# Two sets of mLSTM head buffers, the next head's projections issued during a head's scan

## The diff under test

Queries, keys, transposed keys, values and output gates of an mLSTM head get two buffers each; the transposed keys become bf16. The prologue of a head becomes a generator, which is run two steps a round beside the previous head's scan. It uses `proj_gen`, which takes one PSUM bank (`PBIG.t[2]`) where `proj128` took three in turn. The forward direction's state product leaves that bank for `PN`, which the backward direction uses too. The two state updates move ahead in the scan's order, and the background rate of the delta heads goes from three steps a round to two.

```diff
@@ run_multi, delta heads
-                for _ in range(3):
+                for _ in range(2):
                     if bg[0] is not None:
                         try:
                             next(bg[0])
@@ mLSTM heads
-    QB = fw.sbs("qb", [128, NT], BF16)
+    QBs = [fw.sbs("qb%d" % i, [128, NT], BF16) for i in range(2)]
...
-    KTB = fw.sbs("ktb", [128, NTILE, 128], F32)
+    KTBs = [fw.sbs("ktb%d" % i, [128, NTILE, 128], BF16) for i in range(2)]
...
-    for hb in range(4):
-        proj128(4128 + hb * 128, evac_q)
-        proj128(4640 + hb * 128, evac_k)
+    def b_prologue(hb):
+        b = hb % 2
+        QB, KBB, KTB, VE, OG = QBs[b], KBBs[b], KTBs[b], VEs[b], OGs[b]
...
+        yield from proj_gen(4128 + hb * 128, ev_q)
+        yield from proj_gen(4640 + hb * 128, ev_k)
         for j in range(2):
-            proj128(5152 + hb * 256 + j * 128, evac_v(j))
-            proj128(6176 + hb * 256 + j * 128, evac_o(j))
+            yield from proj_gen(5152 + hb * 256 + j * 128, ev_v(j))
+            yield from proj_gen(6176 + hb * 256 + j * 128, ev_o(j))
         for t in range(NTILE):
...
             cp('act', KTB[:, t, :], ps[:], [ps], [KTB])
+            yield
             for j in range(2):
...
                 cp('dve', VE[:, t, j * 128:(j + 1) * 128], ps[:], [ps], [VE])
+                yield
+
+    def run_bgB(gens, bgl):
+        gens = list(gens)
+        while gens:
+            for g in list(gens):
+                try:
+                    next(g)
+                except StopIteration:
+                    gens.remove(g)
+            for _ in range(2):
+                if bgl[0] is not None:
+                    try:
+                        next(bgl[0])
+                    except StopIteration:
+                        bgl[0] = None
+
+    run_rr([b_prologue(0)])
+    for hb in range(4):
...
+        bgB = [b_prologue(hb + 1) if hb + 1 < 4 else None]
@@ b_scan
-                dc = PBIG.t[2] if d == 0 else PN
+                dc = PN
                 mm(dc[:, 0:257], kp[po:po + 64, :], VE[po:po + 64, t, 0:257], True, True, [kp, VE], [dc])
+                stt('dve', Cb[:, 0:257], C[:, 0:257], EG[:, t, c, 16 + col:17 + col], dc[:, 0:257],
+                    ALU.mult, ALU.add, [C, EG, dc], [Cb])
+                stt('dve', C[:, 0:257], C[:, 0:257], EG[:, t, c, 16 + col:17 + col], dc[:, 0:257],
+                    ALU.mult, ALU.add, [C, EG, dc], [C])
                 yield
                 tm = TMB[d].get()
...
-                stt('dve', Cb[:, 0:257], C[:, 0:257], EG[:, t, c, 16 + col:17 + col], dc[:, 0:257],
-                    ALU.mult, ALU.add, [C, EG, dc], [Cb])
-                stt('dve', C[:, 0:257], C[:, 0:257], EG[:, t, c, 16 + col:17 + col], dc[:, 0:257],
-                    ALU.mult, ALU.add, [C, EG, dc], [C])
@@ scan of a head
-        run_rr([b_pre(0, 0), b_pre(0, 1)])
+        run_bgB([b_pre(0, 0), b_pre(0, 1)], bgB)
         for s in range(NTILE):
             gens = [b_scan(s, 0), b_scan(s, 1)]
             if s + 1 < NTILE:
                 gens += [b_pre(s + 1, 0), b_pre(s + 1, 1)]
-            run_rr(gens)
+            run_bgB(gens, bgB)
+        if bgB[0] is not None:
+            run_rr([bgB[0]])
```

More of the change, by code:

```diff
@@ L1046, in build @@
     fw.scope_begin()
-    QB = fw.sbs("qb", [128, NT], BF16)
+    QBs = [fw.sbs("qb%d" % i, [128, NT], BF16) for i in range(2)]
     KBF = fw.sbs("kbf", [128, NT], F32)
-    KBB = fw.sbs("kbb", [128, NT], BF16)
+    KBBs = [fw.sbs("kbb%d" % i, [128, NT], BF16) for i in range(2)]
     VBR = fw.sbs("vbr", [128, 2, NT], F32)
-    OG = fw.sbs("og", [128, 2, NT], F32)
-    KTB = fw.sbs("ktb", [128, NTILE, 128], F32)
-    VE = fw.sbs("ve", [128, NTILE, 264], BF16)
-    memset('pool', VE[:, :, 256:257], 1.0, [VE])
+    OGs = [fw.sbs("og%d" % i, [128, 2, NT], F32) for i in range(2)]
+    KTBs = [fw.sbs("ktb%d" % i, [128, NTILE, 128], BF16) for i in range(2)]
+    VEs = [fw.sbs("ve%d" % i, [128, NTILE, 264], BF16) for i in range(2)]
+    for _ve in VEs:
+        memset('pool', _ve[:, :, 256:257], 1.0, [_ve])
     HB = [fw.sbs("hb%d" % i, [128, NTILE, 256], F32) for i in range(2)]
@@ L1063, in build, with ev_q, ev_k, ev_v @@
     CNb = [fw.sbs("cnb%d" % i, [128, 264], BF16) for i in range(2)]
[L1065 to L1080, removed]
-    for hb in range(4):
-        proj128(4128 + hb * 128, evac_q)
-        proj128(4640 + hb * 128, evac_k)
+    def b_prologue(hb):
+        b = hb % 2
+        QB, KBB, KTB, VE, OG = QBs[b], KBBs[b], KTBs[b], VEs[b], OGs[b]
+        def ev_q(pb, tb):
+            act(QB[:, tb * 512:(tb + 1) * 512], pb[:], AF.Copy, [pb], [QB], scale=float(128 ** -0.5))
+        def ev_k(pb, tb):
+            cp('dve', KBF[:, tb * 512:(tb + 1) * 512], pb[:], [pb], [KBF])
+            cp('act', KBB[:, tb * 512:(tb + 1) * 512], pb[:], [pb], [KBB])
+        def ev_v(j):
+            def f(pb, tb):
+                cp('dve' if tb else 'act', VBR[:, j, tb * 512:(tb + 1) * 512], pb[:], [pb], [VBR])
+            return f
+        def ev_o(j):
+            def f(pb, tb):
+                act(OG[:, j, tb * 512:(tb + 1) * 512], pb[:], AF.Sigmoid, [pb], [OG])
+            return f
+        yield from proj_gen(4128 + hb * 128, ev_q)
+        yield from proj_gen(4640 + hb * 128, ev_k)
         for j in range(2):
-            proj128(5152 + hb * 256 + j * 128, evac_v(j))
-            proj128(6176 + hb * 256 + j * 128, evac_o(j))
+            yield from proj_gen(5152 + hb * 256 + j * 128, ev_v(j))
+            yield from proj_gen(6176 + hb * 256 + j * 128, ev_o(j))
         for t in range(NTILE):
@@ L1096, in build @@
                 cp('dve', VE[:, t, j * 128:(j + 1) * 128], ps[:], [ps], [VE])
+                yield
[15 more added lines that the diff above has]
+    for hb in range(4):
+        QB, KBB, KTB, VE, OG = QBs[hb % 2], KBBs[hb % 2], KTBs[hb % 2], VEs[hb % 2], OGs[hb % 2]
+        bgB = [b_prologue(hb + 1) if hb + 1 < 4 else None]
         def b_pre(s, d):
```

## The program it belongs to

```python
qk = jnp.einsum('bnhik,bnhjk->bnhij', qc, kc)
def step(carry, xs):                      # one chunk of 64 tokens
    ...
    num = iw[..., None] * jnp.einsum('bhck,bhkv->bhcv', q_i, c) + jnp.einsum('bhij,bhjv->bhiv', dw, v_i)
    den = iw * jnp.einsum('bhck,bhk->bhc', q_i, n) + jnp.sum(dw, axis=-1)
    h = num / jnp.maximum(jnp.abs(den), jnp.exp(-m_t))[..., None]
    ...
    c = dec[..., None, None] * c + jnp.einsum('bhck,bhcv->bhkv', ks, v_i)
    n = dec[..., None] * n + jnp.sum(ks, axis=-2)
```

## Baseline

| | us |
|---|---|
| time, median of 2 runs | 4830.03 (4825.09 to 4834.98) |
| the profiled execution's time | 4804.02 |
| its span on the slowest core | 4802.5 |
| TensorE matmul busy (12393 instructions) | 2904.5 (60%) |
| DVE busy | 1505.7 (31%) |
| ACT busy | 1207.8 (25%) |
| GpSimd busy | 1074.6 (22%) |

### Its profile

One profiled execution on the slowest core, in us unless ns is written; L12 is line 12 of the kernel. 1 busy time (PEld: TensorE's weight loads), 2 busy tenths in 40 slices (PEclk: granted clock), 3 DMA queues, 4 the chain that ended last, 5 costly groups with the idle time before them and its releaser, 6 DMA issues.

```text
span 4802.5 us, 50506 instructions; the slowest of 8 cores (4739.3 to 4802.5 us)
## 1 busy us (share of the span) xinstructions
PE 2904.5 (60%) x12393; PEld 1489.3 (31%) x12393; DVE 1505.7 (31%) x4970; ACT 1207.8 (25%) x3608; POOL 1074.6 (22%) x1733
## 2 busy tenths in 40 slices
PE   2445555565555555565564565448788855688885
PEld 1332332333333333333431122113333322233332
DVE  1023353443434353535525543331110033211002
ACT  4022343343433333434413332221100010211001
POOL 0302212222222222221121101102223311133230
PEclk9656756565655656575575667768888977789896
DMA  4902503223132314140052223437889945589893
GB/s 99 124 2 26 56 17 44 29 29 47 26 51 26 45 25 52 23 54 12 18 66 29 28 26 33 68 62 93 103 105 111 112 91 88 71 105 112 106 117 70
DMA packets 592758, 288.22 MB, mean 60 GB/s; under 512 B 147567, under 2 KB 589114, under 8 KB 589402
## 3 DMA queue, kind: packets, MB, share of 16 engines
q0 software_dynamic: 528144, 231.37, 41.1%
q1 hardware_dynamic: 64330, 53.62, 4.3%
HBM read 499.28 MB, written 16.92 MB: 107 GB/s over the span
## 4 chain that ended last, share of the span: by engine, by line
PE 38%; DMA 21%; DVE 13%; ACT 10%; issue 10%; POOL 6%; DVEq 1%; ACTq 0%; SPq 0%; POOLq 0%
PE pbig L358 27%; DMA wb<-w 9%; PE pbank L358 7%; DMA wb<-w_ada 5%; POOL wb L156 4%; DMA wb<-w_in 3%; PE pbank L361 2%; ACT ug L339 2%; DVE sab L350 1%; DMA bc<-scr_fm 1%; DVE cnb L350 1%; DVE ch L342 1%; PE pnorm L358 1%; DVE ug L342 1%; DVEq L199 1%
## 5 line engine op out<-in xcount | busy, mean ns | idle before, releaser
L358 PE MATMUL pbank<-ch,ch 128*128 128x128 f32 x1792 | 447.2, 401 | 275.6 <-DVE ch L355 97.1
L156 POOL DMA_DIRECT2D wb<-w x512 | 380.6, 763 | 1038.8 <-PE pbig L358 1030.3
L358 PE MATMUL pbig<-h,wb 128*128 128x512 bf16 x2048 | 506.2, 413 | 153.7 <-DMA wb<-w 119.2
L358 PE MATMUL pbig<-hT,wb 128*128 128x512 bf16 x1792 | 483.6, 430 | 114.0 <-DMA wb<-w_in 74.3
L358 PE MATMUL pbig<-rt,wb 128*128 128x512 bf16 x2048 | 494.8, 406 | 76.6 <-DMA wb<-w 74.3
L358 PEld LDWEIGHTS pbank<-ch,ch 128*128 128x128 f32 x1792 | 388.8, 303 | 338.0 <-issue 333.9
L358 PEld LDWEIGHTS pbig<-h,wb 128*128 128x128 bf16 x2048 | 211.9, 105 | 448.0 <-issue 248.7
L358 PEld LDWEIGHTS pbig<-rt,wb 128*128 128x128 bf16 x2048 | 209.4, 103 | 359.6 <-issue 154.9
L358 PEld LDWEIGHTS pbig<-hT,wb 128*128 128x128 bf16 x1792 | 185.3, 108 | 379.6 <-issue 237.9
L358 PE MATMUL pbig<-wb,sT 128*1 128x256 bf16 x768 | 160.9, 389 | 203.8 <-DMA wb<-w_ada 203.4
L354 ACT ACTIVATE ch<-pbank 128x128 fp32r<-128x128 f32 x640 | 160.9, 275 | 463.1 <-PE pbank L358 196.3
(11 more groups left out here) (229 smaller groups left out, 4008.2 us busy)
## 6 DMA issues: line engine op xcount, KB each, us to landing
wb<-w POOLq DMA_DIRECT2D x512, 256.0 KB, 6.3
wb<-w_ada POOLq DMA_DIRECT2D x192, 256.0 KB, 7.5
wb<-w_in POOLq DMA_DIRECT2D x224, 128.0 KB, 4.0
bc<-scr_fm SPq DMA_DIRECT2D x256, 64.0 KB, 4.3
wb<-w_out POOLq DMA_DIRECT2D x64, 256.0 KB, 6.3
xs<-xin SPq DMA_DIRECT2D x8, 1024.0 KB, 5.6
xy<-xin SPq DMA_DIRECT2D x8, 1024.0 KB, 4.8
y<-xy SPq DMA_DIRECT2D x8, 1024.0 KB, 4.0
```

The lines of the kernel that those rows point to most:

```text
L156: o = Op(q, lambda e: e.dma_start(out=out, in_=in_, **kw), is_dma=True)
L358: return fw.op('pe', lambda e: e.matmul(out, lhsT, rhs, start=start, stop=stop), r=r, w=w)
```

## Timing with the edit

Run time went down by 1.8%.

The changed kernel took 4729.66 us (median of 11 runs) against 4826.4 us for the kernel before (10 runs): ratio 0.982, 95% interval 0.977 to 0.986. That is 88 us less at 4826 us, with 66 to 110 us inside the interval. Some executions run slower, with one die at a lower clock; ratios, intervals and the differences worked out from them leave these out, the medians do not.

The account below looks back on a forecast made before the run. In the mLSTM stage, TensorE was taken as the only engine shared by two phases, scan and projections. Sum: 4830 - 15 (mLSTM heads) - 50 (delta heads) = 4765 us, range 4670 to 4840.

Parts of the forecast that it names:

- the delta part: Delta heads: background rate falling from three steps to two was to save 50 us.
- the mLSTM part: mLSTM stage: running three of four prologues under a scan was to give net -15 us.
- About 7 us in each of 7 heads: Delta heads: spreading background evenly and softening weight waits was to save about 7 us in each of 7 heads.
- At most 3 x 54 us: mLSTM stage: three prologues of projections and transposes moved under a scan, at most 162 us, little of it kept.
- 10 us kept in each of three heads: mLSTM heads: of the work moved under scans, a saving of 10 us was to remain in each of three heads.
- up to 22 us a head: mLSTM scan: state products and updates of both directions one after the other in one bank, 1.4 us a chunk, 16 chunks.
- a slower clock: mLSTM projections: at clock 0.83 instead of 1.0 the 192 matmuls were to cost 54 us, not 45.
- evacuation waits: mLSTM projections: one PSUM bank instead of three was to add waits for evacuation; no size given.
- The turns in TensorE's queue: mLSTM stage: all matmuls stay on one in-order queue, so little of the hidden work should be kept; no separate size.
- The first prologue and the last scan: mLSTM stage: these two were to give back 15 us together.
- The way to a slower kernel: Interleaved mLSTM stretches: thinner TensorE work keeps the clock at 0.5, ending near 4870 us; chance of slower 0.11.

## Review

### Why the total was right and its parts were not

**The main cause.** The gain comes from the delta heads' background rate, three steps a round to two, and from nothing else. That edit alone took 4658.2 us against 4793.58 us (ratio 0.974). The mLSTM overlap alone took 4880.62 us against 4815.85 us (ratio 1.013). Stage by stage, in the full change: delta heads -152 us, mLSTM heads +69 us, output projection and feed-forward +0.5 us.

**The total.** Forecast 4765 us with a range of 4670 to 4840; measured 4729.66 us. The forecast gain of 65 us and the measured 88 us are close by luck, because two errors cancelled: the delta part was sized a third of what it is (50 against 152 us), and the mLSTM part had the wrong sign (15 us gained against 69 us lost).

**"About 7 us in each of 7 heads" for the rate.** Right in mechanism, too small. From the first to the eighth state load a delta head took 267.8 us before and 246.9 us with the rate alone: 20.9 us a head. With the delta heads' weight loads left out, the two rates gave 237.6 and 229.4 us a head: 8.2 us remain (10.1 of 20.5 us by the medians of the eight cores). So some 10 to 13 us a head come from the loads and 8 to 10 us from the spacing. An adaLN block is six background steps; at rate three it lasts two rounds, at rate two three, which gives the next load that much longer to land. This way of the loads' share is argued: leaving the loads out also freed GpSimd, which issues them. The forecast took one head's 20.9 us of waiting for `w_ada` as what could be softened, and priced a fraction of it. It did not size the other side: counted by the generators' yields, a head has 111 background steps and 58 rounds to put them in before the next head needs them; at three a round they fill 37 and leave 21 rounds empty, at two they fill 56. The last delta head, which has no background, took 153 us both times; by that measure the background of the others added 115 us at rate three and 94 us at rate two.

**"At most 3 x 54 us" to be hidden in the mLSTM stage.** Too large. A scan is timed here from the first matmul of its first chunk to that of its last. From the end of a scan to the start of the next it was 84.5 us before and is 39.0 us after (means of three): 45 us are hidden, about the bare 44.7 us of matmuls. The forecast read a head as 68 us of scan and 79 us of the rest; the trace has 64 and 84.5. The rest of the gap is the epilogue and the start of the scan, a latency chain that does not shrink.

**"10 us kept in each of three heads."** Wrong in sign. A head's period went from 148.6 to 158.3 us (mean of three): the scan with projections under it takes 119 us instead of 64, 55 us more, for 45 us hidden. The forecast had up to 22 us a head for the two directions' state products, which now come one after the other in a shared bank. In these scans that costs 12 us: with a bank of its own for the backward direction they take 107.4 us on average. This alone turns the sign, since the three periods then come to 437.5 us against 445.7 before and 475.0 in the changed kernel. The other 43 us are what the forecast sized too small, with a slower clock at 9 us a head and evacuation waits without a figure. The last scan, which has nothing under it, took 86.2 us instead of 63.3, and that this is the forecast's 22 us is luck. Only half of it is the shared bank (10.8 us). The other half (11.2 us more when the updates went back to their old place) is the order of issue, which the forecast had not seen as a cost: four state updates ahead of the normaliser hold back the output copies, and these hold the accumulators of the next chunk. In the scans with projections under them the old order changed nothing that shows (106.8 us instead of 107.4). The Trainium skill, page "PSUM — Partial Sum Buffer", section "PSUM bank collisions raise a hardware error", says to guard PSUM by bank and quadrant and not by address. No run here shows what that rule costs: both directions write the same 257 columns of the shared bank, so the second product would wait for the first one's update under a guard by address too (0.68 us of TensorE idle in the chunk looked at).

**The turns in TensorE's queue.** The forecast named the one in-order queue and hardly priced it. With bank and order both mended, the scan still took 104 to 112 us under projections against 64 us alone. In such a head the 192 projection matmuls are busy for about 45 us, and TensorE idles some 14 us more in front of them, mostly for the evacuation of their single bank and for weights. A scan that has to take its turns in that same in-order queue grows by 40 to 48 us, and the gap between scans shrinks by 47. That the queue is what stretches it is read from these numbers; no run set it apart from the single bank. On balance the overlap then hid little: against the kernel with the rate alone, 12 us in three heads (434.3 against 446.1 us), less than the 20 us that the first prologue lost (74.7 against 54.4 us), so that the mLSTM heads took 604.5 us against 596.8 us.

**The first prologue and the last scan.** Forecast +15 us for both, measured 39: 16.1 us for the first prologue (57.8 to 73.9 us, from the last adaLN row to the first scan; it has one bank in place of three, and TensorE idles 13.6 us before its projection matmuls, all of it until that bank is evacuated, against 3.6 us before) and 22.9 us for the last scan. With the 29 us that the three heads between them lost (475.0 against 445.7 us) and 1 us behind the last scan these are the 69 us of the mLSTM stage. Nothing runs beside the first prologue, so it could keep three banks; this was not tried.

**The clock.** The way to a slower kernel was to be a clock that stays at 0.5 through merged stretches. It did not: in the changed kernel it was granted 0.82 to 1.00 in the first 75 us of the three scans with projections under them, read in windows of 25 us, and 0.83 in the delta heads' projection stretch, as before. The scan without background stayed at 0.50.

**What stays open.** The split of the rate's gain between loads and spacing is 40 to 60% either way, depending on whether times or stages are compared, and the loads' share may lie in their landing or in GpSimd's queue. The share of the single projection bank in the stretched scans and in the first prologue was read from waits and not tried alone; nor were the transposed keys in bf16.

### What to carry to other kernels

Before moving work under a dependent chain, ask whose queue both use: where the moved work is TensorE time and the chain's steps pass through TensorE too, the chain can grow by what is hidden. Give work that runs alone, like the first prologue here, the form that is fastest alone. Spread background work over all the rounds there are, so that it ends just when it is needed. Time the parts of a change one by one: here one digit gave -2.6% and the large edit alone +1.3%.

### Not expected of the hardware and the schedule

The scan's own matmuls became cheaper under projections, where TensorE's granted clock was 0.82 to 1.00 instead of 0.50: in the changed kernel the first matmul of a chunk has a median of 284 to 328 ns there, against 376 ns in the scan alone. It did not pay for what the scan lost. And the order of issue on DVE, with the same operations and the same banks, was worth 11.2 us in a 75 us scan that ran alone, and nothing that shows in the scans that shared TensorE with projections.
